# Band masks of a dilated attention: affine selects on GpSimd in place of products with a table on VectorE, and narrower end tiles

### What does this kernel compute?

```python
mask = (jnp.abs(rel) <= radius)[None] & ((kpos >= 0) & (kpos < L))[:, None, :]
s = jnp.where(mask[None, None, :, None], s, NEG_INF)
lse = jax.nn.logsumexp(s, axis=-1)
p = jnp.exp(s - lse[..., None])
o = jnp.einsum('brnqhk,brnkhd->brnqhd', p.astype(v.dtype), vb)
```

### What does the change do?

The product with the table goes, and the table with its load. GpSimd sets the elements outside the band to zero by affine selects, in place, in the buffer PT: for dilations 1 and 4 two selects per tile, one for each half of its queries, so four per group; for dilation 16 two selects per group, over four tiles at once. The planner puts the mask into GpSimd's list and charges it 0.8 us instead of 0.42 us. A key tile at the end of a sequence (2 of 16 tiles for dilation 1, 8 of 16 for dilation 4) meets 192 queries, not 256, in the scores, the exponential, the mask and the values.

```diff
-        self.busy = {"act": 0.0, "dve": 0.0}
+        self.busy = {"act": 0.0, "dve": 0.0, "pool": 0.0}
...
         def mask():
             self.number("mask", i)
-            self.dve.append(("mask", i))
-            self.masked[i] = self.charge("dve", 0.42, at)
+            self.pool.append(("mask", i))
+            self.masked[i] = self.charge("pool", 0.8, at)
...
+def window(g, n):
+    if g == 2:
+        return 0, 128
+    last, step = (NT - 1, 4) if g == 0 else (3, 16)
+    at = n if g == 0 else n % 4
+    lo = max(2 * step * at - step, 0)
+    return lo, min(2 * step * at + 3 * step, 2 * step * (last + 1)) - lo
+
+def columns(i):
+    jp, hh, g, tl = GROUPS[i]
+    at = [0]
+    for n in tl:
+        at.append(at[-1] + window(g, n)[1] * (16, 4, 1)[g])
+    return at
...
-        masks = bfv(O_C1, 1280)
...
+        def band_halves(i):
+            jp, hh, g, tl = GROUPS[i]
+            at = columns(i)
+            if g == 2:
+                v = PT[i % 6].rearrange("p (m a) -> p m a", m=4)
+                return [(v[:, :, 0:64], [[0, 4], [1, 64]], 64, -1), (v[:, :, 64:128], [[0, 4], [-1, 64]], 0, 1)]
+            found = []
+            for m, n in enumerate(tl):
+                a0, w = window(g, n)
+                step = (4, 16)[g]
+                mid = 2 * step * (n if g == 0 else n % 4) + step - a0
+                v = PT[i % 6][:, at[m]:at[m + 1]].rearrange("p (d a) -> p d a", a=w)
+                if g == 0:
+                    v = v.rearrange("p (c b) a -> p c b a", c=4)
+                for a, b, sign in ((0, mid, 1), (mid, w, -1)):
+                    dims = [[sign, 4], [4 * sign, 4], [16 * sign, b - a]] if g == 0 else [[sign, 4], [4 * sign, b - a]]
+                    unit = (16, 4)[g]
+                    found.append((v[..., a:b], dims, 128 + unit * (a - mid) if sign > 0 else unit * (mid - a), -sign))
+            return found
...
                     for m, n in enumerate(tl):
-                        o = where(step)[:, m * W:(m + 1) * W]
+                        o = where(step)[:, at[m]:at[m + 1]]
+                        a0, w = window(g, n)
                         if g == 0:
-                            a0 = qwin(0, n)
-                            r = Qv[:, :, :, a0:a0 + 16]
+                            r = Qv[:, :, :, a0:a0 + w]
...
-                    e.activation(out=PT[i % 6], in_=where(("S", i)), func=AF.Exp, scale=0.125).then_inc(taken(("S", i))[0], 1)
+                    w = columns(i)[-1]
+                    e.activation(out=PT[i % 6][:, 0:w], in_=where(("S", i))[:, 0:w], func=AF.Exp,
+                                 scale=0.125).then_inc(taken(("S", i))[0], 1)
...
-                elif kind == "mask":
-                    i = step[1]
-                    g, tl = GROUPS[i][2], GROUPS[i][3]
-                    e.wait_ge(*taken(("S", i)))
-                    if i == 0:
-                        e.wait_ge(mask_in, 16)
-                    nt = (NT, 4, 0)[g]
-                    m0 = 2048 if g == 2 else g * 1024 + (0 if tl[0] % nt == 0 else (512 if tl[-1] % nt == nt - 1 else 256))
-                    e.tensor_tensor(out=PT[i % 6], in0=PT[i % 6], in1=masks[:, m0:m0 + 512], op=ALU.mult).then_inc(mask_done, 1)
...
+            nought = e.to_reg(0.0)
...
             for step in plan.pool:
                 kind = step[0]
-                if kind == "ones":
+                if kind == "mask":
+                    i = step[1]
+                    e.wait_ge(*taken(("S", i)))
+                    halves = band_halves(i)
+                    for v, pattern, base, slope in halves:
+                        m = e.affine_select(out=v, in_=v, pattern=pattern, compare_op=ALU.is_ge, fill=nought,
+                                            base=base, channel_multiplier=slope)
+                    m.then_inc(mask_done, 1)
+                elif kind == "ones":
...
-            e.dma_start(out=f32v(O_C1, 1280), in_=c_pk[:, 448:1728]).then_inc(mask_in, 16)
```

More of the change, by code:

```diff
@@ L495, in build_program @@
     c_cs = din("c_cs", (32, 4096))
-    c_pk = din("c_pk", (128, 1728))
+    c_pk = din("c_pk", (128, 448))
     c_icnt = din("c_icnt", (1, 64))
@@ L516, in build_program @@
         x_in = sems("x_in", 6)
-        g0_in, pk_in, mask_in, misc_in = sem("g0_in"), sem("pk_in"), sem("mask_in"), sem("misc_in")
+        g0_in, pk_in, misc_in = sem("g0_in"), sem("pk_in"), sem("misc_in")
         cs_in = sems("cs_in", 4)
@@ L781, in _ @@
                     slot = u % 4
-                    W = 512 // len(tl)
+                    at = columns(i)
                     if first_of_unit(i):
@@ L790, in _ @@
                     for m, n in enumerate(tl):
-                        o = where(step)[:, m * W:(m + 1) * W]
+                        o = where(step)[:, at[m]:at[m + 1]]
+                        a0, w = window(g, n)
                         if g == 0:
-                            a0 = qwin(0, n)
-                            r = Qv[:, :, :, a0:a0 + 16]
+                            r = Qv[:, :, :, a0:a0 + w]
                             o = o.rearrange("p (c b a) -> p c b a", c=4, b=4)
                         elif g == 1:
-                            a0 = qwin(1, n)
-                            r = Qv[:, n // 4, :, a0:a0 + 64]
+                            r = Qv[:, n // 4, :, a0:a0 + w]
                             o = o.rearrange("p (b a) -> p b a", b=4)
@@ L821, in _ @@
                         lh = Vf[w % 4][:, (nv * 2 + jp % 2) * 192 + hh * 64:(nv * 2 + jp % 2) * 192 + hh * 64 + 128]
+                        a0, na = window(g, n)
+                        p = pt[:, at[m]:at[m + 1]]
                         if g == 0:
-                            a0 = qwin(0, n)
                             for c in range(4):
-                                mm = e.matmul(bank(c).rearrange("p (b a) -> p b a", b=4)[:, :, a0:a0 + 16], lhsT=lh,
-                                              rhs=pt[:, m * W + c * 64:m * W + (c + 1) * 64].rearrange("p (b a) -> p b a", b=4),
+                                mm = e.matmul(bank(c).rearrange("p (b a) -> p b a", b=4)[:, :, a0:a0 + na], lhsT=lh,
+                                              rhs=p.rearrange("p (c b a) -> p c b a", c=4, b=4)[:, c, :, :],
                                               start=(n == 0), stop=False, skip_group_check=True)
                         elif g == 1:
-                            a0 = qwin(1, n)
-                            mm = e.matmul(bank(n // 4).rearrange("p (b a) -> p b a", b=4)[:, :, a0:a0 + 64], lhsT=lh,
-                                          rhs=pt[:, m * W:(m + 1) * W].rearrange("p (b a) -> p b a", b=4),
+                            mm = e.matmul(bank(n // 4).rearrange("p (b a) -> p b a", b=4)[:, :, a0:a0 + na], lhsT=lh,
+                                          rhs=p.rearrange("p (b a) -> p b a", b=4),
                                           start=False, stop=False, skip_group_check=True)
                         else:
-                            mm = e.matmul(bank(n // 4)[:, (n % 4) * 128:(n % 4 + 1) * 128], lhsT=lh, rhs=pt[:, m * W:(m + 1) * W],
+                            mm = e.matmul(bank(n // 4)[:, (n % 4) * 128:(n % 4 + 1) * 128], lhsT=lh, rhs=p,
                                           start=False, stop=(m == len(tl) - 1), skip_group_check=True)
@@ L1527, in _constants @@
         band[:, g, 152:160] = (np.abs(i_ + 128 - c_) <= r)[:, 120:128]
[L1528 to L1542, removed]
+    bits = np.concatenate([rot, ident, band.reshape(128, -1)], axis=1).astype(f32).view(np.uint32) >> 16
     c_pk = (bits[:, 0::2] | (bits[:, 1::2] << 16)).astype(np.uint32).view(f32)
```

### Where does the old version spend its time?

How to read it: one execution, slowest core, us unless ns; L and a number is a source line. 1 busy time by engine, 2 the same in 40 slices (tenths; PEclk the granted TensorE clock), 3 DMA queues, 4 the chain that set the end, 5 groups by cost and what they waited for, 6 DMA issues and landing times.

```text
span 1121.7 us, 19671 instructions; the slowest of 8 cores (1118.7 to 1121.7 us)
## 1 busy us (share of the span) xinstructions
PE 1085.4 (97%) x6896; PEld 591.7 (53%) x6896; DVE 509.5 (45%) x807; ACT 478.0 (43%) x904; POOL 95.5 (9%) x133
## 2 busy tenths in 40 slices
PE   3999999999999999999999999999999999999997
PEld 2857565558765885444444444444444444444443
DVE  4753657665367675343447777222111111222222
ACT  5535577766576666322225888211111111222221
POOL 6620000000000000001000000111111000000000
PEclk9999999999999999999999999999999999999999
DMA  9951211121132205616005751655555220343331
GB/s 238 209 84 20 39 20 20 20 39 20 20 57 39 41 3 85 122 20 94 1 1 176 219 151 57 94 75 75 76 76 76 39 37 1 99 121 109 110 108 57
DMA packets 31918, 82.66 MB, mean 74 GB/s; under 512 B 4016, under 2 KB 4272, under 8 KB 31696
## 3 DMA queue, kind: packets, MB, share of 16 engines
q0 software_dynamic: 18768, 36.31, 22.4%
q1 hardware_dynamic: 13056, 45.10, 13.7%
HBM read 100.93 MB, written 16.78 MB: 105 GB/s over the span
## 4 chain that ended last, share of the span: by engine, by line
PE 85%; ACT 6%; DVE 3%; issue 3%; DMA 2%; ACTq 0%; DVEq 0%; SPq 0%
PE ps L664 48%; PE ps L912 14%; PE ps L732 7%; PE ps L802 3%; PE ps L863 2%; PE ps L857 2%; PE ps L744 2%; ACT arena L1049 2%; PE ps L707 2%; DMA arena<-x 2%; PE ps L825 1%; PE ps L830 1%; ACT arena L978 1%; DVE arena L1263 1%; PE ps L834 1%
## 5 line engine op out<-in xcount | busy, mean ns | idle before, releaser
L664 PE MATMUL ps<-arena 128*128 128x512 bf16 x2944 | 673.7, 379 | 2.0 <-ACT arena L978 0.9
L664 PEld LDWEIGHTS ps<-arena 128*128 128x128 bf16 x2944 | 284.9, 98 | 323.3 <-issue 4.6
L912 PE MATMUL ps<-arena 128*128 128x512 bf16 x704 | 152.1, 379 | 0.0
L1289 DVE TENSOR_TENSOR arena<-ps,arena 128x512 bf16<-128x512 f32 x76 | 52.6, 692 | 207.5 <-PE ps L664 206.8
L1099 ACT ACTIVATE arena<-ps 128x512 f32<-128x512 f32 x76 | 45.4, 597 | 213.0 <-PE ps L664 212.9
L1000 ACT ACTIVATE arena<-ps 128x512 bf16<-128x512 f32 x160 | 95.3, 596 | 65.0 <-PE ps L802 62.8
L912 PEld LDWEIGHTS ps<-arena 128*128 128x128 bf16 x704 | 68.9, 98 | 83.1
L978 ACT ACTIVATE arena<-ps 64x512 bf16<-64x512 f32 (+1 forms) x134 | 79.5, 593 | 50.7 <-PE ps L707 49.4
L732 PE MATMUL ps<-arena 128*128 128x256 bf16 x768 | 97.1, 279 | 1.4 <-ACT arena L978 1.0
L1154 DVE TENSOR_TENSOR arena<-ps,arena 128x512 bf16<-128x512 f32 x96 | 66.4, 692 | 70.3 <-PE ps L664 69.6
L1176 DVE TENSOR_TENSOR arena<-arena 128x512 bf16<-128x512 bf16 x160 | 65.8, 420 | 54.8 <-ACT arena L1000 53.8
(11 more groups left out here) (86 smaller groups left out, 825.8 us busy)
## 6 DMA issues: line engine op xcount, KB each, us to landing
arena<-x SPq DMA_DIRECT2D x32, 512.0 KB, 6.7
y<-arena SPq DMA_DIRECT2D x31, 512.0 KB, 3.9
arena<-y SPq DMA_DIRECT2D x16, 512.0 KB, 5.4
arena<-w_qk POOLq DMA_DIRECT2D x24, 256.0 KB, 6.3
arena<-w_fg POOLq DMA_DIRECT2D x22, 256.0 KB, 5.3
arena<-w_fu POOLq DMA_DIRECT2D x22, 256.0 KB, 7.2
arena<-w_fd POOLq DMA_DIRECT2D x11, 512.0 KB, 9.4
arena<-w_gt POOLq DMA_DIRECT2D x16, 256.0 KB, 5.9
```

Of the source, the lines that this page charges most:

```text
L664: m = e.matmul(where(key), lhsT=lhs, rhs=rhs, start=(c == 0), stop=(c == 7))
L912: m = e.matmul(where(key), lhsT=hid[f][:, i * 128:(i + 1) * 128], rhs=Wd[:, f, HALF[half]], start=(f == 0), stop=(f == NF - 1))
L1289: e.tensor_tensor(out=hid[f][:, tb * 512:(tb + 1) * 512], in0=where(("ff", f, tb, 1)), in1=sring[n % 4], op=ALU.mult).then_inc(taken(("ff" ...
```

### How fast was the old version?

| what | before |
|---|---|
| median of 3 runs | 1124.4 us (1122.98 to 1146.23) |
| the profiled execution: its time, its span | 1123.27 us, 1121.7 us |
| TensorE (PE) busy | 1085.4 us, 97% |
| VectorE (DVE) busy | 509.5 us, 45% |
| ScalarE (ACT) busy | 478.0 us, 43% |
| GpSimd (POOL) busy | 95.5 us, 9% |
| TensorE busy from 100 to 450 us of the span | 340.1 of 350 us |
| TensorE's waits for VectorE from 100 to 450 us | 1.1 us in the line of the scores (L802), 0.9 us in the line of the values (L830) |

### Did it help?

Run time stayed within half a per cent, down by 0.35%.

The changed kernel takes 1119.97 us (median of 6 runs, 1118.5 to 1120.63) beside 1124.45 us for the kernel before in the same count of runs: ratio 0.9965, 95% interval [0.9954, 0.9975], or 1124.45 x 0.0035 = 3.9 us less (2.8 to 5.2 us by the interval). Some executions, that of 1146.23 us among them, are longer by 2% or more, with four of the eight cores at a lower granted clock (0.89 to 0.91 in one of 1221.57 us); the ratios leave them out, the medians do not.

A forecast was written before the change was run, and what follows sets the result against it. The prediction took TensorE to set the time in the attention stretch, busy about 340 of 350 us. From 1124.4 us it took 4 us for narrower end tiles and 1 us for VectorE's relief: about 1119.5 us, range 1114 to 1142 us.

The forecast's parts named there:

- fewer columns through TensorE: TensorE's end-tile matmuls in scores and values: 64 columns fewer save about 0.03 us, 160 times; 4.8 us at most, about 4.
- the relief of VectorE: In attention, VectorE's 160 products (65.8 us) lie beside the path; removing them saves at most 2.0 us, booked at 1 us.
- still fits: Dense stretch: scores every 1.6 us, exponential ending 2.4 us before the values need the mask, so a 1.4 us select fits.
- The price of a select: On GpSimd, 512 columns cost 0.45 to 0.8 us plus piece starts: 0.9 to 1.4 us per group, some 180 us in all.
- The counter-case: At 2.2 us of selects per group, GpSimd is slowest where groups come every 1.6 us: about 1170 us; over 2% slower: 0.15.

### Why was the prediction right?

**The main cause: fewer columns through TensorE.** With the narrow end tiles put alone into the kernel before, and the products still on VectorE, the time was 1119.51 us, ratio 0.9965 [0.9952, 0.9977]; the whole change measured 0.9965 [0.9954, 0.9975]. The forecast booked about 4 us for this, at about 0.03 us for 64 columns. The profile's busy times give 2.1 us in the scores (80 matmuls, 26 ns each), 1.7 us in the values of dilation 4 (64 matmuls, 27 ns each) and 0.1 us in the values of dilation 1, where 64 pieces went from 64 to 48 columns: 3.9 us. TensorE was busy for 340 of 350 us from 100 to 450 us, the stretch of the attention, so what it no longer does comes off the time one for one. The Trainium skill, "TensorE: Matmul & The Clock Gate", section "Back-to-back issue gap", gives N/2.4 + 2.5 ns for a matmul of N columns by itself at the full clock, and one price of about 25 ns for all N from 1 to 64. The trace agrees on the slope (26 to 27 ns for 64 columns). Below 64 columns it cannot test the page: 16 columns less saved the 64 pieces hardly anything (0.1 us in all), but a piece of 64 costs 21.9/512 = 43 ns here, and each has a weight load of its own (20.3 us of loads for the 512 pieces), so either may set that price.

**The step that was mis-sized: the relief of VectorE, booked at 1 us.** The forecast allowed 2.0 us for TensorE's waits that VectorE ended, and took half. With the masks moved to GpSimd and the tiles left wide, the time was 1123.85 us against 1123.84 us, ratio 1.0001 [0.9991, 1.001]: no gain was measured, and the booked 1 us lies at the edge of the interval. The relief itself was there and larger than booked: between the narrow tiles with products and with selects, TensorE's longer waits for ScalarE and VectorE in the attention fell from 8.5 to 5.9 us in all. But TensorE got 2.3 us of new waits for GpSimd, which the sum had put at nothing because a select of 1.4 us "still fits". With only one select per group (the rest of the mask left out) the time fell by about 2.2 us more, to 0.9945 [0.9931, 0.9959] of the kernel before, so these waits were on the path. The argument by the usual distance between an exponential and its values missed that the selects share GpSimd's list with the loads of weights: 2.1 of the 2.3 us fell right behind the start of a load, 1.4 of them at one, where GpSimd stood 2.69 us for TensorE and 1.08 us for the load's start while a finished exponential waited for its mask. That the sum (1119.5 us) came so near to 1119.97 us is in part luck: a relief booked too low and a wait booked at nothing almost cancel.

**The price of a select was right on average, but not for every group.** The forecast was 0.9 to 1.4 us per group, by GpSimd's memsets and copies. Measured: 1.17 us of busy time per group over all 160, but 0.80 us for the two selects of dilation 16, 1.05 to 1.07 us for the four of dilation 4 and 1.46 to 1.48 us for the four of dilation 1. The stretch from which the forecast took its distance of 1.6 us between groups has none of dilation 1; elsewhere some of those came 1.3 to 1.4 us apart, so there the selects did not fit (TensorE waited 0.17 us for them in one such place). The Trainium skill, "GPSIMD Engine Reference", section 3.1, puts the best case of a loop on GpSimd at 769 ns for 512 elements; the two selects of dilation 16, 512 columns in 0.80 us, come near it. Columns and number of pieces do not make up the price alone: four selects over the same 448 columns take 1.07 us in dilation 4 and 1.48 us in dilation 1, whose pattern has one more level and shorter runs (8 columns against 32 in a select of 128). Which of the two costs the time was not tested.

**The counter-case was the right danger, and too small.** It said that GpSimd would set the pace at 2.2 us per group and that the time would be about 1170 us. With each select made twice (2.05 us per group of dilation 4, 2.86 us of dilation 1, back to back) the kernel took 1193.14 us. The forecast priced 80 groups in dense stretches. In the run GpSimd was busy 46 to 48 of 50 us in six of the seven stretches from 150 to 500 us (39 us in the other), so TensorE waited 55.8 us for it; and TensorE's own busy time grew by 20.6 us, at most about half of it longer work.

### What carries over to other kernels?

Where TensorE is busy 97% of a stretch, each column less through it is worth its full time, and 66 us of VectorE's work beside it were worth no measurable gain: price a change by the engine that sets the end. An idle engine that takes over a step brings its own list with it, so look at what stands ahead of the step there (here a load that waits for TensorE), not only at the step's length, and price the step for each shape that it comes in. Such a move can leave the time the same and still use up the slack: here twice the select cost 6%.

### What did the runs show that was not expected?

In the run with the selects made twice TensorE's granted clock fell, on all eight cores alike (a mean of 0.983 to 0.990 over the span, against 0.996 to 0.999 in the kernel after). The stretches from 200 to 350 us of that run (TensorE busy, PEld, VectorE, ScalarE and GpSimd busy, granted clock, DMA share, GB/s):

```profile
200.00:250.00 50.00, 39.25 (x271) 20.30 (x272) 24.44 (x38) 25.56 (x45) 47.82 (x151) 0.97 0.07 12
250.00:300.00 50.00, 43.56 (x351) 30.47 (x349) 15.93 (x25) 27.32 (x50) 46.50 (x146) 0.90 0.20 33
300.00:350.00 50.00, 42.23 (x352) 31.13 (x350) 10.64 (x17) 22.00 (x39) 39.38 (x127) 0.97 0.08 12
```

A mean of 0.90 means that part of the stretch ran at 1.2 GHz and the rest at 2.4 GHz; before it TensorE had been busy for 39.25 of 50 us. In the kernels without these waits the granted clock stayed at 1.00 from 100 to 450 us. So waits that open on TensorE may cost more than their own length. An estimate of the most that the clock can have cost: it was 0.97 in four and 0.90 in one of the seven stretches from 150 to 500 us, which makes 2 x 50 x (4 x 0.03 + 0.10) = 22 us at 1.2 GHz, and at 2.4 GHz the same work would have taken half, 11 us less. That is about the 10.8 us by which TensorE's work grew line by line, but no run shows the one without the other.

The waits for GpSimd in the kernel after are the same to a tenth of a microsecond on all eight cores of the profiled execution (1.7 us in two places and 0.6 us in two), so they look like a matter of the order of the lists and not of chance.
